# A gated linear-recurrence mixer in a trunk layer: the norm and output gate multiplied on GpSimd, ahead of VectorE's pass over PSUM

## The diff under test

VectorE's first pass, PSUM times rstd into ntmp, is gone. GpSimd gets an item that multiplies rstd by the SiLU gate (zogs) into ntmp, and VectorE reads the PSUM output once, times the norm weight, times ntmp. The bank of po is now free after that pass (v_oa) and no longer after the first one (v_on), and the buffers of rstd are free after GpSimd's product (p_on).

```diff
@@ -348,7 +348,7 @@
                 "ada": ((v_mod, n),), "rms": ((a_rs, 2 * n - 1),),
                 "zog": tuple((a_zog, 3 * n - 2 + s) for s in range(3)),
                 "pf": ((a_sg, 2 * n - 1), (a_sg, 2 * n)), "pq": ((a_q, n),), "sc": ((v_sc, n),),
-                "po": ((v_on, n),), "nm": ((a_ors, 2 * n - 1),),
+                "po": ((v_oa, n),), "nm": ((a_ors, 2 * n - 1),),
                 "p1": ((v_pm, n),), "p2": ((a_ob, n),),
                 "mrg": ((a_gate, 2 * n - 1), (a_gate, 2 * n), (v_m, 2 * n - 1), (v_m, 2 * n)),
                 "wo": ((v_res, n),), "fo": ((v_res, 24 + n),), "ff": ((a_ff, n), (v_act, n)),
@@ -722,7 +722,7 @@
                     n, r = TGS[it[2]][1], N[it] % 2
                     act.wait_ge(t_full, full(it, 0))
                     if N[it] > 2:
-                        act.wait_ge(v_on, N[it] - 2)
+                        act.wait_ge(p_on, N[it] - 2)
                     act.activation(rstd[:, r, 0:n], ps_of(it, 0)[:, 0:n], AF.Ln, bias=EPS,
                                    scale=1.0 / 128).then_inc(a_ors, 1)
                     act.wait_ge(a_ors, 2 * N[it] - 1)
@@ -885,15 +885,10 @@
                     _, hh, tg = it
                     t0, n, g = TGS[tg]
                     r = N[it] % 2
-                    dve.wait_ge(a_ors, 2 * N[it])
-                    if N[it] > 2:
-                        dve.wait_ge(v_oa, N[it] - 2)
-                    dve.tensor_tensor(ntmp[:, r, 0:n], ps_of(("po", hh, tg), 0)[:, 0:n], rstd[:, r, 0:n],
-                                      ALU.mult).then_inc(v_on, 1)
-                    dve.wait_ge(v_on, N[it])
-                    dve.wait_ge(a_zog, 3 * hh + tg + 1)
-                    dve.scalar_tensor_tensor(oaT[:, hh, t0:t0 + n], ntmp[:, r, 0:n], hng[:, hh:hh + 1],
-                                             zogs[:, hh % 2, t0:t0 + n], ALU.mult, ALU.mult).then_inc(v_oa, 1)
+                    dve.wait_ge(p_on, N[it])
+                    dve.wait_ge(t_full, full(("po", hh, tg), 0))
+                    dve.scalar_tensor_tensor(oaT[:, hh, t0:t0 + n], ps_of(("po", hh, tg), 0)[:, 0:n], hng[:, hh:hh + 1],
+                                             ntmp[:, r, 0:n], ALU.mult, ALU.mult).then_inc(v_oa, 1)
                 elif kind == "p1" and it[2] == 2:
                     g = it[1]
                     for tg in range(3):
@@ -1000,6 +995,16 @@
                                 pool.wait_ge(v_S, v_s_of(hh, dr, cp))
                                 pool.tensor_scalar(sbf[:, dr, c, :], Xb[:, dr, cp, :], eout[:, dr, cp:cp + 1],
                                                    ein[:, dr, c:c + 1], ALU.mult, ALU.mult).then_inc(p_sb, 1)
+                elif kind == "nm":
+                    _, hh, tg = it
+                    t0, n, g = TGS[tg]
+                    r = N[it] % 2
+                    pool.wait_ge(a_ors, 2 * N[it])
+                    pool.wait_ge(a_zog, 3 * hh + tg + 1)
+                    if N[it] > 2:
+                        pool.wait_ge(v_oa, N[it] - 2)
+                    pool.tensor_tensor(ntmp[:, r, 0:n], rstd[:, r, 0:n], zogs[:, hh % 2, t0:t0 + n],
+                                       ALU.mult).then_inc(p_on, 1)
                 elif kind == "end":
                     hh = it[1]
                     if hh >= 1:
```

More of the change, by code:

```diff
@@ L321, in build_nc @@
             sem("v_" + s) for s in ("ti", "bb", "lm", "hs", "mc", "qq", "kt", "S")]
-        v_sc, v_on, v_oa, v_pm, v_m, v_mg, v_act, v_res, v_fin = [
-            sem("v_" + s) for s in ("sc", "on", "oa", "pm", "m", "mg", "act", "res", "fin")]
-        p_z, p_sq, p_kk, p_kd, p_sb, p_end = [sem("p_" + s) for s in ("z", "sq", "kk", "kd", "sb", "end")]
+        v_sc, v_oa, v_pm, v_m, v_mg, v_act, v_res, v_fin = [
+            sem("v_" + s) for s in ("sc", "oa", "pm", "m", "mg", "act", "res", "fin")]
+        p_z, p_sq, p_kk, p_kd, p_sb, p_end, p_on = [sem("p_" + s) for s in ("z", "sq", "kk", "kd", "sb", "end", "on")]
         ORDER_OF = {k: [it for it in ORDER if it[0] == k] for k in ("rms",)}
```

## What the kernel has to compute

```python
def hgrn2_branch(zq, zf_fwd, zf_bwd, zi, zog, lb, norm_g, s0_fwd, s0_bwd):
    ...
    o = o_f + flip(o_b)
    o = o * lax.rsqrt(jnp.mean(o * o, axis=-1, keepdims=True) + EPS)
    o = o * norm_g.astype(jnp.float32).reshape(N_HEADS_A, HEAD_A)
    o = o.reshape(B, T, D_A) * jax.nn.silu(zog.astype(jnp.float32))
    return o.astype(zq.dtype), S_f, S_b

def trunk_layer(...):
    ...
    h = rmsnorm(x, norm1_g) * (1.0 + scale1) + shift1
    zq, zf_fwd, zf_bwd, zi, zog, zpool, zga, zgb = jnp.split(h @ w_in, SPLITS, axis=-1)
    o_a, S_f, S_b = hgrn2_branch(zq, zf_fwd, zf_bwd, zi, zog, lb, hgrn_norm_g, s0_fwd, s0_bwd)
    pm = pool_minus_self_2d(zpool) if grid else pool_minus_self_1d(zpool)
    o_b = ...   # pm times pool_w, group by group
    merged = jax.nn.sigmoid(zga) * (o_a @ w_branch_a) + jax.nn.sigmoid(zgb) * (o_b @ w_branch_b)
    x = x + gate1 * (merged @ w_out)
    ...         # RMSNorm, SwiGLU FFN, gated residual
```

## Where the time went without the edit

| what | before |
|---|---|
| time, median of 3 runs | 910.67 us (907.49 to 912.36) |
| the profiled execution's own time | 909.26 us |
| its span, slowest core (core 2) | 907.7 us |
| busy TensorE, VectorE, ScalarE, GpSimd | 676.5, 305.1, 223.8, 141.8 us |
| chain that ended last | PE 64%, DMA 12%, DVE 9%, ACT 4%, POOL 4% |

### Profiler output for the unedited kernel

One profiled execution on the slowest core, in us unless ns is written; L12 is line 12 of the kernel. 1 busy time (PEld: TensorE's weight loads), 2 busy tenths in 40 slices (PEclk: granted clock), 3 DMA queues, 4 the chain that ended last, 5 costly groups with the idle time before them and its releaser, 6 DMA issues.

```text
span 907.7 us, 11628 instructions; the slowest of 8 cores (894.2 to 907.7 us)
## 1 busy us (share of the span) xinstructions
PE 676.5 (75%) x3920; PEld 362.4 (40%) x3920; DVE 305.1 (34%) x494; ACT 223.8 (25%) x361; POOL 141.8 (16%) x160
## 2 busy tenths in 40 slices
PE   0139768484946845966999955596999999999962
PEld 0014335343534322433555522343555555555530
DVE  0034274738475211322344427210212222111118
ACT  0266626355260211211222016210111111000010
POOL 1000154353425000000000043000000000000043
PEclk9999959686775778887999976887999999999985
DMA  8990203230502799043333402224243242233306
GB/s 170 243 161 2 46 1 77 47 76 7 102 16 47 177 208 278 3 82 70 70 70 60 80 1 47 49 45 94 47 81 60 47 70 56 46 56 60 64 0 231
DMA packets 28168, 71.43 MB, mean 79 GB/s; under 512 B 3152, under 2 KB 12624, under 8 KB 24144
## 3 DMA queue, kind: packets, MB, share of 16 engines
q0 software_dynamic: 6768, 44.57, 27.3%
q1 hardware_dynamic: 21344, 26.12, 10.0%
HBM read 107.38 MB, written 7.86 MB: 127 GB/s over the span
## 4 chain that ended last, share of the span: by engine, by line
PE 64%; DMA 12%; DVE 9%; issue 4%; ACT 4%; POOL 4%; SPq 3%; DVEq 0%; ACTq 0%; POOLq 0%
PE ps L427 35%; PE ps L598 10%; DMA pstr<-poolA 5%; PE ps L574 4%; PE ps L583 4%; SPq L1025 3%; PE ps L467 2%; POOL sqb L969 2%; DMA ring<-wffin 2%; DVE ntmp L792 2%; PE ps L455 2%; PE ps L504 2%; DMA ring<-w_mrg 2%; PE ps L502 1%; PE ps L553 1%
## 5 line engine op out<-in xcount | busy, mean ns | idle before, releaser
L427 PE MATMUL ps<-hT,ring 128*128 128x512 bf16 (+1 forms) x1824 | 354.8, 356 | 37.5 <-DMA ring<-wffin 18.1
L427 PEld LDWEIGHTS ps<-hT,ring 128*128 128x128 bf16 x1824 | 181.9, 100 | 200.4 <-issue 62.6
L932 DVE TENSOR_TENSOR actT<-ps,ntmp 128x512 bf16<-128x512 f32 (+1 forms) x66 | 39.7, 602 | 168.8 <-PE ps L427 166.0
L598 PE MATMUL ps<-actT,ring 128*128 128x512 bf16 (+1 forms) x528 | 95.4, 344 | 0.0
L752 ACT ACTIVATE ntmp<-ps 128x512 f32<-128x512 f32 (+1 forms) x66 | 34.6, 526 | 172.2 <-PE ps L427 171.7
L598 PEld LDWEIGHTS ps<-actT,ring 128*128 128x128 bf16 x528 | 51.6, 98 | 43.6
L455 PE MATMUL ps<-sqb,onesb 128*128 128x512 bf16 (+1 forms) x72 | 27.6, 536 | 50.8 <-POOL sqb L969 35.2
L925 DVE SCALAR_TENSOR_TENSOR xT<-ps,modT,xT 128x512 f32<-128x512 f32 (+1 forms) x48 | 31.8, 662 | 97.5 <-PE ps L598 79.4
L915 DVE TENSOR_TENSOR m<-ps,sg 128x512 f32<-128x512 f32 (+1 forms) x48 | 28.9, 603 | 79.6 <-PE ps L574 74.3
L743 ACT ACTIVATE sg<-ps 128x512 f32<-128x512 f32 (+1 forms) x48 | 25.1, 526 | 95.8 <-PE ps L427 95.7
L969 POOL TENSOR_TENSOR sqb<-xT 128x2048 bf16<-128x2048 f32 (+1 forms) x12 | 37.2, 3103 | 52.6 <-DVE xT L925 31.4
(11 more groups left out here) (106 smaller groups left out, 637.1 us busy)
## 6 DMA issues: line engine op xcount, KB each, us to landing
ring<-w_ada POOLq DMA_DIRECT2D x12, 1024.0 KB, 10.4
ring<-wffin POOLq DMA_DIRECT2D x11, 1024.0 KB, 8.3
pstr<-poolA SPq DMA_DIRECT2D x4, 2048.0 KB, 18.2
ring<-w_mrg POOLq DMA_DIRECT2D x8, 768.0 KB, 7.1
ring<-wffout POOLq DMA_DIRECT2D x8, 704.0 KB, 6.1
xT<-x SPq DMA_DIRECT2D x4, 1024.0 KB, 12.7
ring<-w_head POOLq DMA_DIRECT2D x4, 1024.0 KB, 8.9
y<-xT SPq DMA_DIRECT2D x8, 512.0 KB, 2.9
```

Of the source, the lines that this page charges most:

```text
L427: ins = pe.matmul(pt[:, 0:n], w[:, kc, :], hT[:, kc, t0:t0 + n], start=kc == 0, stop=kc == KC - 1)
L598: ins = pe.matmul(pt[:, 0:n], w[:, kc, :], actT[:, kc, t0:t0 + n], start=kc == 0, stop=kc == FC - 1)
L932: dve.tensor_tensor(actT[:, j, t0:t0 + n], ps_of(it, 1)[:, 0:n], ntmp[:, N[it] % 2, 0:n], ALU.mult).then_inc(v_act, 1)
```

## On the chip

Change in run time: +0.89%.

The changed kernel took 918.96 us (median of 9 runs; lowest 915.48), the kernel before 911.16 us in the runs beside it (lowest 907.43). The ratio is 1.0089, with a 95% interval of 1.0058 to 1.0119: the change made the kernel slower by about 8 us. Medians include a few disturbed runs; the ratio leaves them out.

What follows compares the result with a forecast made beforehand. The prediction took a wait chain through VectorE, ScalarE and GpSimd, with TensorE waiting, as the bound in overlapped rounds, and chained bank waits in the last. About 2 and 1.5 us, summed as about 3 more, gave 913.5 us, range 909 to 918.

Steps and rivals of the forecast that it cites:

- About 1.5 us of it reach the end: Last round: the last gate pass comes some 2.4 us later; partly hidden by the state store, about 1.5 us lengthens the kernel.
- Three such rounds: about 2 us: Overlapped rounds: first group's gate pass about 0.3 us later, second group's product costing 0.1 to 1.0 us; about 2 us together.
- The other side: Overlapped rounds: products finish during VectorE's scans, six passes of about 0.65 us leave the chain, store hides last round; about 907 us.

## Afterwards

### Why the prediction was wrong

The direction was right and the size was not: forecast were 913.5 us and a range up to 918 us, measured were 918.96 us, 7.8 us more than the kernel before beside it. The main cause is a term that the forecast did not have, a weight load that GpSimd now issues late: it is worth 3.3 to 5.0 us of the some 8 us lost. A second term, the last round, was put too low by 1.6 us. (The forecast's terms of 2 and 1.5 us add up to 3.5 and not to the 3 that it went by; that does not bear on the outcome.)

**The missing term, and the main cause.** The forecast counted GpSimd's products only as arithmetic, and put what stands behind them in GpSimd's list at nothing. But GpSimd also issues the weight loads, in the order of its list, and the three products of the last round stand ahead of the next 1 MB load and wait for ScalarE. So this load moved from 10 to 11 us ahead of the first 2 MB pooling matrix to 1 us ahead of it, out of a stretch in which the DMA engines now idle, into the one where the matrices are waited for. When the changed kernel issued that load early, with every product left on GpSimd, it took 914.98 us, 4.5 us more than the kernel before beside it instead of 7.8, so 3.3 us came back. When the kernel before issued it late, with no product moved, it took 914.40 us, 3.9 us more than before by the medians, or 5.0 by the ratio of the runs. The mean length of the pooling stage over the cores went the same way: 40.9 us before, 44.3 with the change, 39.8 with the load early, 46.3 with only the load late. The load is in flight beside the first matrix, and SyncE's issues behind that matrix take longer: on the slowest cores 8.66 us for three small ones with only the load late, and 1.76 us in the changed kernel with the load early. The Trainium skill, in "Trainium Kernel Development and Optimization", section Key Constraints, says that DMAs issued from the SyncE, ScalarE and GpSimd queues run on the same 16 DMA engines and interleave. The runs agree: beside the late load of GpSimd's queue, SyncE's first matrix took 15.6 us (with the change) and 15.8 us (with only the load late) from issue to landing, on the mean of the cores, against 9.9 us before. That sharing does not by itself say why the issues take longer, and no run here shows why; but they do, and SyncE's second matrix followed the first after 8.5 and 9.1 us, against 3.2 us without the late load.

**"About 1.5 us of it reach the end": mis-sized.** The forecast had the last gate pass of the last round 2.4 us later, and hid 0.9 us of that behind the state store, which the pooling load also waits for. The last round grew by 3.1 us (21.5 to 24.6 us on the mean of the cores). The way from rstd to the free bank grew by 1.48 us a group, not 1.1: the product of 128x512 took 1.15 us instead of the estimated 1.0, and GpSimd began it 0.25 us after rstd, where 0.16 had been counted (with the forecast's own terms the sum would have been 1.2). And the store hid none of it from the pooling matmuls, which follow the last gate pass by 18.5 us before and by 18.8 after. The path to them does not run through the store, nor through the last gate pass. It runs through the second group's bank: the third norm matmul waits for it, TensorE takes the matmuls of the pooling input right behind that norm matmul, and their first copy out of PSUM starts 4.0 us after it on every core, before and after. These copies and the matrices' issue wait for the last gate pass too, but for the copies it had ended 1.0 us or more earlier. First before, then after (releaser in brackets):

```profile
302.64 0.37 PE L540 MATMUL ps<-sqb,onesb 128*128 128x256 bf16 x1 [2.20 <-DVE ntmp L891]
306.66 0.69 DVE L801 CAST zpool<-ps 128x512 bf16<-128x512 f32 x1 [1.35 <-PE ps L467]
307.07 0.37 PE L540 MATMUL ps<-sqb,onesb 128*128 128x256 bf16 x1 [3.47 <-DVE oaT L890]
311.09 0.69 DVE L801 CAST zpool<-ps 128x512 bf16<-128x512 f32 x1 [1.01 <-PE ps L467]
```

The store did cover a little of the delay of the first matrix, which was issued 0.7 us after the end of the last gate pass before and 0.24 us after it with the change (means of the cores), so 0.45 us and not 0.9. With the change in the last round only, gate chain and late load together cost 5.5 us (7.2 by the ratio).

**"Three such rounds: about 2 us": right in its mechanism, and near in size partly by luck.** The forecast had a first group's gate pass start 0.3 us later in each round, and 0.1 to 1.0 us more from the second group's product. With the change in the overlapped rounds only, the kernel took 912.25 us, 1.7 us more than before, with an interval that reaches no change; these rounds grew by 2.7 us in the profiled execution. But from the first scan to the third norm matmul each of the three rounds grew by about 1.3 us (13.5 to 14.8 us, mean of the cores with a complete record), 4 us in all; TensorE's matmuls at the start of the following rounds were faster and gave part of it back, which the forecast did not have (the last section has the numbers). Both mechanisms named are in the trace. On the slowest cores, in round two and counted from the start of the first scan, the first group's gate pass ended 0.6 us later, and the second group's product held up a neighbouring VectorE pass, which put q's product another 0.9 us back. VectorE's timeline after, round two:

```profile
212.47 2.52 DVE L827 TENSOR_TENSOR h1c<-lsv,fneg 128x10 f32<-128x10 f32 x1
215.10 1.01 DVE L830 TENSOR_TENSOR lin<-h1c,BBt 128x10 f32<-128x10 f32 x1
216.03 1.48 DVE L837 TENSOR_TENSOR qT<-q,SGt 128x1280 bf16<-128x1280 f32 x1
```

GpSimd's timeline after, the same stretch:

```profile
211.65 3.32 POOL L979 TENSOR_TENSOR kT<-kT,LFt 128x1280 bf16<-128x1280 bf16 x1 [4.03 <-ACT LFt L694]
214.93 1.15 POOL L1006 TENSOR_TENSOR ntmp<-rstd,zogs 128x512 f32<-128x512 f32 x1
```

Passes over 10 elements last 2.52 and 1.01 us, and each ends with a GpSimd operation, at 214.97 and 216.08 us. Before, in the same round, one such pass was held by the k product, and q's product began at 214.85 us. The Trainium skill, in the "GPSIMD Engine Reference", section Specifications, says that GpSimd shares its SBUF interfaces with VectorE, with contention for VectorE instructions that have two SBUF inputs; both held passes have two, and the trace agrees. The scan in front of them has two as well and took its usual 2.82 us; there it was the k product, begun in the scan's last 0.9 us, that took longer, 3.32 us against 2.62 before.

**The other side**, that GpSimd's products would be done while VectorE still scans, did not come: in round two rstd ended at 206.20 us, the scan at 206.44 us and the product at 207.62 us, so VectorE waited.

### What to carry to other kernels

Before work is moved to an engine, read what else is in its list behind the place, above all the transfers that it issues: an item that waits there holds back every load behind it. Issue the load ahead of the waiting item; here that gave back 3.3 of 7.8 us. And a fused pass that reads PSUM last releases its bank last: where a later matmul waits for the bank, taking a pass off the engine can lengthen the loop.

### What the runs showed of the hardware

TensorE gave back part of the latency in the overlapped rounds. In round two the way from the first scan to the third norm matmul grew by 1.56 us (203.93 to 217.37 us on the slowest core before, 203.61 to 218.61 on that after), by about 1.3 us on the mean of the cores, and the three rounds together grew by only 2.7 us. The 24 matmuls of the gate projection that open the next round were faster: 6.80 us before (core 2) and 5.57 after (core 3) at the start of round three. Both follow a stretch of small matmuls at a granted clock of 0.50, which is the lower level of 1.2 GHz. The window of those matmuls in the kernel before (columns: stretch, its length, busy PE, PEld, DVE, ACT, POOL, granted clock, DMA share, GB/s):

```profile
234.20:241.00 6.80, 6.80 (x30) 3.10 (x29) 1.96 (x8) 2.49 (x4) 3.54 (x8) 0.67 0.17 20
```

And in the kernel after:

```profile
235.70:241.20 5.50, 5.50 (x30) 2.73 (x29) 1.93 (x8) 2.37 (x3) 3.54 (x8) 0.82 0.00 1
```

The mean granted clock of the stretch was 0.67 before and 0.82 after, so TensorE was back at the upper level earlier in it. The gain was seen on every core whose record of these matmuls is complete (6.4 to 6.8 us before, 5.4 to 5.6 us after, six cores each), and also with the change in the overlapped rounds only (5.5 to 5.6 us); with the change in the last round only it was absent (6.4 to 6.8 us). At the start of round two the same matmuls took 6.1 to 6.6 us before and 5.4 to 5.9 after. Why the clock came back earlier was not tried.

Also not expected was that the issue of three small transfers could hold SyncE for 6 to 10 us while a load of GpSimd's queue was in flight (24 cores of three kernels), against 1.4 to 3.3 us without it (24 cores of the other three). The hold ended 0.2 to 1.3 us before that load landed, on every core.
